# Mixer projections as three passes of split operands instead of fp32 matmuls

## The chip, the cores and the metric

The kernel runs on one core of a Trainium2 chip. The metric is the device time of one execution in microseconds (us), here as the median of three runs.

## The reference

The kernel is a trunk of two layers over 256 tokens of width 1024. Each layer has a mixer and a feed-forward part; the first layer's feed-forward is dense, the second's is a mixture of 8 experts with 2 per token.

```python
h = rms_norm(x, norm1_g)                       # 256 x 1024
p = h @ w_in                                   # columns: x (512), gate (512), q (512), k and v of three branches, gates
lru = gelu(gate) * rg_lru(conv(x_in))          # 512 wide, scanned over time
att = gates * (compressed, selected and window attention of 8 heads)    # 512 wide
x = x + concat(norm(lru), norm(att)) @ w_out
x = x + ffn(rms_norm(x, norm2_g))              # swiglu, dense in layer 0, experts in layer 1
```

The products with `w_in` and `w_out` are the ones that the change concerns.

## The kernel before, in words

All five engines run programs of their own that meet at semaphores; the order on each engine is the order of the code. Weights come through `ring`, three slots of 6144 columns: `freed` and `load` (L386, L395) say which semaphore a slot's next load waits for. The mixer has eight pieces: k (0), q (1), the rest of k, v and gates (2), the compression weights (3), x (4), gate (5), and w_out for attention (6) and for the LRU (7).

**Norm.** ACT sums the squares (`norm_root`), DVE scales the rows into `xn` (L965), TensorE (PE) transposes them, and ACT and DVE each copy four of the eight row blocks into `hT` (L644, L979).

**Projections.** `project` (L1430) has the rows of `hT` as stationary operand and 256, 512 or 280 columns of weights as moving one; `lru_project` (L1435) has the weights stationary and 256 tokens moving. Both are fp32 matmuls straight from `ring`. The x and gate projections are spread through the attention as filling.

**Attention.** Eight pairs i = 0 to 7 of heads and token halves pass through PE `score`, DVE `scores` (L1084), ACT `exps` (L757), DVE `normal` (L1093 to L1099), PE `turn`, copies by ACT and DVE (`turned`), PE `values`. In the same loop stand the LRU's gates (L1445), `att_out` (L774: ACT scales the attention's output into `mixA`, L776 squares it), and `out_part` (L1583), the products with w_out.

**LRU tail.** GpSimd (POOL) computes the input of the recurrence (L558 to L564), DVE scans it (L1181), POOL multiplies by the gate and squares (L572, L573), ACT scales into `mixT` (L824), PE sums the squares (L1654) and multiplies by w_out.

**Feed-forward.** Here the weights are already split: ACT rounds a unit of 1024 columns to fp32r (`wh`, L838 and L892), DVE subtracts it from the original (`wl`, L1223 and L1194), and PE makes three passes, high by high, low rows by high weights, and high rows by low weights (L1688, L1689, L1692 and L1782, L1784, L1787).

## Time and profile before

| what | value |
|---|---|
| median of 3 runs | 1290.17 us (1288.27 to 1290.18) |
| the profiled execution's own time | 1289.8 us |
| its span, first to last instruction | 1288.0 us |
| PE busy, matmuls | 1237.3 us (96%) |
| DVE busy | 938.8 us (73%) |
| ACT busy | 847.9 us (66%) |
| POOL busy | 139.8 us (11%) |
| first mixer, first product to first dense product | 21.05 to 169.29 us |
| dense part | 169.29 to 358.7 us |
| second mixer and routing | 370.57 to 522.71 us |
| experts | 522.71 us to the end |

A row of the timeline gives its start, its length, engine, line, operation, operands, shape and count; the bracket says how long the engine stood idle before it and what it waited for. An fp32 matmul is recorded as two instructions, so "x64" are 32 of them. The records overlap in length; the pace of a stream is the distance of starts.

### The profile page before, as it was taken

To read this page: it belongs to the slowest core of one execution; us is meant where nothing else is said; L and a number is where in the kernel's file an instruction comes from. 1 tells how busy PE (TensorE), PEld (TensorE's weight loads), DVE (VectorE), ACT (ScalarE), POOL (GpSimd) and SP (SyncE) were. 2 spreads that over 40 slices of the span, in tenths; PEclk is the share of its full clock that TensorE was granted. 3 is DMA by queue.
4 is the path that set the end of the run, shared out by engine and by line. 5 is a ranking of instruction groups with operands and counts; after the bars stand their busy time and mean duration, and the time that the engine had idled before them with its cause. 6 is when DMAs were issued, how large, how long until landed. Compare 5 with 4: busy or idle time off the path is not lost.

```text
span 1288.0 us, 18996 instructions
## 1 busy us (share of the span) xinstructions
PE 1237.3 (96%) x6560; PEld 1021.6 (79%) x6560; DVE 938.8 (73%) x1302; ACT 847.9 (66%) x1164; POOL 139.8 (11%) x124
## 2 busy tenths in 40 slices
PE   5999989999979999999999999999999999999996
PEld 4687489999966765888888888888888888888885
DVE  1266355555422855799999999998998998998995
ACT  3247254444421474778887887987887887888884
POOL 2004400000000063010110110200200200201000
PEclk9999979999989999999999999999999999999998
DMA  7551525555317316699999999999999999999993
GB/s 250 182 146 34 174 96 195 196 197 196 132 36 233 94 67 245 233 356 388 370 383 376 377 385 367 381 384 372 380 386 364 386 384 367 374 397 362 367 389 88
DMA packets 120174, 357.12 MB, mean 277 GB/s; under 512 B 5377, under 2 KB 30137, under 8 KB 120132
## 3 DMA queue, kind: packets, MB, share of 16 engines
q1 hardware_dynamic: 115168, 346.24, 72.8%
q0 software_dynamic: 2928, 10.03, 2.9%
q8 instruction: 27, 0.44, 0.1%
q10 hardware_dynamic: 2036, 0.29, 0.1%
q14 instruction: 15, 0.12, 0.0%
HBM read 350.23 MB, written 6.30 MB: 277 GB/s over the span
## 4 chain that ended last, share of the span: by engine, by line
issue 56%; PE 31%; POOL 5%; DVE 3%; ACT 3%; ACTq 1%; POOLq 0%; DVEq 0%
PE bank L1432 6%; PE bank L1702 5%; PE bank L1590 4%; PE bank L1688 3%; PE bank L1438 3%; PE bank L1692 3%; PE bank L1689 3%; POOL stamp L585 2%; POOL out_dram L610 1%; PE bank L1486 1%; POOL xrow L592 1%; DVE arena L1084 0%; ACT arena L757 0%; DVE wl L1194 0%; ACT arena L723 0%
## 5 line engine op out<-in xcount | busy, mean ns | idle before, releaser
L1194 DVE TENSOR_TENSOR wl<-ring,wh 128x1024 fp32r<-128x1024 f32 (+2 forms) x576 | 636.5, 1138 | 60.5 <-ACT wh L892 40.4
L892 ACT ACTIVATE wh<-ring 128x1024 fp32r<-128x1024 f32 (+2 forms) x576 | 559.5, 988 | 128.7 <-PE bank L1787 125.1
L1782 PE MATMUL bank<-wh,xgh 128*128 128x512 f32 (+1 forms) x768 | 227.2, 377 | 1.4 <-DVE xgl L1338 1.4
L1787 PE MATMUL bank<-wl,xgh 128*128 128x512 f32 (+1 forms) x768 | 225.0, 374 | 0.0
L1784 PE MATMUL bank<-wh,xgl 128*128 128x512 f32 (+1 forms) x768 | 223.9, 373 | 0.0
L1787 PEld LDWEIGHTS bank<-wl,xgh 128*128 128x128 f32 x768 | 135.3, 188 | 25.9
L1784 PEld LDWEIGHTS bank<-wh,xgl 128*128 128x128 f32 x768 | 134.9, 188 | 26.3
L1782 PEld LDWEIGHTS bank<-wh,xgh 128*128 128x128 f32 x768 | 134.3, 188 | 25.6 <-DVE xgl L1338 1.6
L1223 DVE TENSOR_TENSOR wl<-ring,wh 128x1024 fp32r<-128x1024 f32 x66 | 80.2, 1225 | 69.6 <-ACT wh L838 69.6
L838 ACT ACTIVATE wh<-ring 128x1024 fp32r<-128x1024 f32 x66 | 69.3, 1059 | 76.7 <-PE bank L1692 57.1
L1782 PE MATMUL bank<-wh,ehidTh 128*128 128x512 f32 x352 | 113.2, 395 | 0.0
L1787 PE MATMUL bank<-wl,ehidTh 128*128 128x512 f32 x352 | 111.2, 390 | 0.0
L1784 PE MATMUL bank<-wh,ehidTl 128*128 128x512 f32 x352 | 111.1, 389 | 0.0
L585 POOL TENSOR_TENSOR stamp<-ones 128x1 f32<-128x1 f32 x15 | 31.5, 2101 | 623.0 <-DVE yrow L1392 531.8
L1688 PE MATMUL bank<-ehidTh,wh 128*128 128x256 f32 x352 | 87.9, 287 | 2.6 <-DVE ehidTl L973 2.6
L1689 PE MATMUL bank<-ehidTl,wh 128*128 128x256 f32 x352 | 87.7, 286 | 0.0
L1784 PEld LDWEIGHTS bank<-wh,ehidTl 128*128 128x128 f32 x352 | 66.1, 188 | 13.9
L1787 PEld LDWEIGHTS bank<-wl,ehidTh 128*128 128x128 f32 x352 | 66.1, 188 | 13.9
L1432 PE MATMUL bank<-ring,hT 128*128 128x256 f32 (+2 forms) x256 | 72.8, 446 | 2.2 <-ACT hT L644 1.2
L1782 PEld LDWEIGHTS bank<-wh,ehidTh 128*128 128x128 f32 x352 | 63.9, 188 | 11.8
L1688 PEld LDWEIGHTS bank<-ehidTh,wh 128*128 128x128 f32 x352 | 68.7, 195 | 3.3 <-DVE ehidTl L973 3.0
L1432 PEld LDWEIGHTS bank<-ring,hT 128*128 128x128 f32 x256 | 49.6, 195 | 24.7 <-issue 16.7
(314 smaller groups left out, 1383.1 us busy)
## 6 DMA issues: line engine op xcount, KB each, us to landing
ring<-in_moe_w_gate_dram SPq DMA_DIRECT2D x32, 2048.0 KB, 8.6
ring<-in_moe_w_up_dram SPq DMA_DIRECT2D x32, 2048.0 KB, 8.9
ring<-in_moe_w_down_dram SPq DMA_DIRECT2D x32, 2048.0 KB, 9.3
ring<-in_moe_w_gate_dram SPq DMA_DIRECT2D x16, 1536.0 KB, 7.5
ring<-in_moe_w_up_dram SPq DMA_DIRECT2D x16, 1536.0 KB, 9.2
ring<-in_moe_w_down_dram SPq DMA_DIRECT2D x8, 3072.0 KB, 12.6
ring<-in_w_in_dram SPq DMA_DIRECT2D x8, 2048.0 KB, 7.9
ring<-in_ffn_w_gate_dram SPq DMA_DIRECT2D x11, 1024.0 KB, 5.5
```

The source lines that it names most:

```text
L585: pool.tensor_tensor(stamp[:, i:i + 1], ones[:, 0:1], ones[:, 0:1], ALU.mult)
L838: act.activation(dense_in(wh, n), dense_source(g, u), ACT.Copy).then_inc(S["dwh_ready"], 1)
L892: act.activation(unit_in(wh, u), unit_source(u), ACT.Copy).then_inc(S["wh_ready"], 1)
L1194: dve.tensor_tensor(unit_in(wl, u), unit_source(u), unit_in(wh, u).bitcast(F32), ALU.subtract)\
L1223: dve.tensor_tensor(dense_in(wl, n), dense_source(g, u), dense_in(wh, n).bitcast(F32), ALU.subtract)\
L1432: last = mm(o, hT[:, k, t * P:(t + 1) * P], w[:, k, lo:lo + n], start=(k == 0), stop=(k == KD - 1))
L1688: mm(o, h, dxh[:, 4 * kh + k, :], start=(kh == 0 and k == 0), stop=False, skip_group_check=True)
L1689: mm(o, h, dxl[:, 4 * kh + k, :], start=False, stop=False, skip_group_check=True)
L1702: last = mm(bank[4 + 2 * t + c][:, :], a[:, i % 4, t * P:(t + 1) * P], dense_in(b, n)[:, 0, c * 512:(c + 1) * 512], start=(i == 0 and a is ...
L1782: mm(b[:, 0:hi - lo], high, h[:, lo:hi], start=first, stop=False, skip_group_check=True)
L1784: mm(b[:, 0:hi - lo], low, h[:, lo:hi], start=False, stop=False, skip_group_check=True)
L1787: last = mm(b[:, 0:hi - lo], high, rest[:, lo:hi], start=False, stop=last_one, skip_group_check=True)
```

## The change

The products with `w_in` and `w_out` are made as the feed-forward's are. The weights of a mixer are cut into 28 units of 1024 columns (the four of piece 2 have 560): units 0 to 3 are k (M_K), 4 to 7 q, 8 to 11 the rest of k, v and gates (M_B), 12 to 15 x (M_X), 16 to 19 gate (M_G), 20 to 23 w_out for attention (M_A), 24 to 27 w_out for the LRU (M_L). `high_unit` is ACT's rounding of a unit, `rest_unit` the subtraction, by DVE, or by POOL for units 15 to 19. Four slots hold units; ACT may write unit n once PE is done with unit n - 4 (`munit_used`). The rows are split too: `hTh` by ACT and `hTl` by DVE, all eight blocks each, the attention's output into `mixAh` and `mixAl`, the LRU's into `mixTh` and `mixTl`.

`project` now takes one unit, that is two row blocks k of all columns, so k is the outer loop and several accumulators stay open. The ring is laid out anew: the mixer's pieces stand 4096 columns apart in its first two thirds, and three of the four unit slots lie in the last third; the FFN's second piece, which lies there, waits for the last product of the mixer (`room`). `freed` now names a piece's last subtraction. Some tiles of the arena overlap others that are dead by then. The norm's transposes of layer 0's feed-forward use banks 4 to 7, and the dense products wait for four blocks of `hTl` instead of all eight.

```diff
+M_K, M_Q, M_B, M_X, M_G, M_A, M_L, MIX_UNITS = 0, 4, 8, 12, 16, 20, 24, 28
+MSLOTS = 4
+POOL_UNITS = range(M_X + 3, M_A)
+MIX_AT = 4096
...
+        mixw = ring_scope.enter_context(nc.sbuf_tensor("mixw", [P, MSLOTS - 1, 2, D], F32R))
+        ring_scope.close()
         ring = sb("ring", [P, SLOTS, SLOT])
+        mixw3 = sb("mixw3", [P, 2, D], F32R)
...
+        def piece_range(p):
+
+            i = p % (MIX_PIECES + FFN_PIECES)
+            if i < MIX_PIECES:
+                return (i + 1) % SLOTS * MIX_AT, MIX_AT
+            return (0, 2, 1)[(i - MIX_PIECES) % SLOTS] * SLOT, SLOT
+
         def piece_at(p):
-            return ring[:, p % SLOTS, :]
+            a, n = piece_range(p)
+            return ring.rearrange("p s n -> p (s n)")[:, a:a + n]
+
...
+        def mix_source(l, n):
+
+            p = l * (MIX_PIECES + FFN_PIECES) + mix_piece(n)
+            i = n % 4
+            if n < M_X:
+                return ring3(p, KD, W_KW if n >= M_B else 512)[:, 2 * i:2 * i + 2, :]
+            return ring3(p, KD, 512)[:, :, i * P:(i + 1) * P] if n < M_A else ring3(p, 4, D)[:, i, :]
+
+        def rest_name(l, n):
+
+            if n in POOL_UNITS:
+                return "mwl_pool", len(POOL_UNITS) * l + n - POOL_UNITS[0] + 1
+            own = MIX_UNITS - len(POOL_UNITS)
+            return "mwl_ready", own * l + n + 1 - (len(POOL_UNITS) if n >= M_A else 0)
+
+        def high_unit(eng, l, n):
+
+            if n % 4 == 0:
+                wait_piece(eng, l * (MIX_PIECES + FFN_PIECES) + mix_piece(n))
+            used = MIX_UNITS * l + n - MSLOTS + 1
+            if n >= MSLOTS:
+                eng.wait_ge(S["munit_used"], used)
+            eng.activation(mix_shape(mix_high(n), n), mix_source(l, n), ACT.Copy).then_inc(S["mwh_ready"], 1)
+
+        def rest_unit(eng, l, n):
+
+            eng.wait_ge(S["mwh_ready"], MIX_UNITS * l + n + 1)
+            eng.tensor_tensor(mix_shape(mix_rest(n), n), mix_source(l, n), mix_shape(mix_high(n), n).bitcast(F32), ALU.subtract)\
+               .then_inc(S[rest_name(l, n)[0]], 1)
...
+            def room(p):
+
+                a, n = piece_range(p)
+                names = dict()
+                for q in range(max(p - 5, 0), p):
+                    b, m = piece_range(q)
+                    if q == p - SLOTS or (a < b + m and b < a + n):
+                        names.update(freed(q))
+                if a + n > SLOTS * MIX_AT and p < MIX_PIECES + SLOTS:
+                    names["munit_used"] = MIX_UNITS
+                for name, count in names.items():
+                    sp.wait_ge(S[name], count)
 
             def load(p, dst, src):
 
-                if p >= SLOTS:
-                    name, count = freed(p - SLOTS)
-                    sp.wait_ge(S[name], count)
+                room(p)
...
+                for n in POOL_UNITS:
+                    rest_unit(pool, l, n)
...
+                for n in range(3):
+                    high_unit(act, l, n)
                 norm_turned(2 * l, R_G1 + 8 * l)
...
+                for n in range(3, 7):
+                    high_unit(act, l, n)
+                act.wait_ge(S["munit_used"], MIX_UNITS * l + M_Q)
+                act.activation(kcraw, bank[4][:, :].rearrange("p (t d) -> p t d", t=NT), ACT.Copy).then_inc(S["kc_raw"], 1)
...
+                high_unit(act, l, 16)
...
+                high_unit(act, l, 17)
+                high_unit(act, l, 18)
...
                 exps(0)
                 lru_copied(1)
+                high_unit(act, l, 19)
...
+                    if i in (0, 1, 5, 6):
+                        high_unit(act, l, M_A + (0, 1, 0, 0, 0, 2, 3)[i])
...
+                high_unit(act, l, M_L)
+                high_unit(act, l, M_L + 1)
                 act.wait_ge(S["ysq_ready"], L)
                 for m in range(NC_LRU):
-                    act.activation(mixT[:, m, :], xc[:, m, :], ACT.Copy,
+                    act.activation(mixTh[:, m, :], xc[:, m, :], ACT.Copy,
                                    scale=par[:, R_OG + 8 * l + m:R_OG + 8 * l + m + 1]).then_inc(S["ymix_ready"], 1)
+                high_unit(act, l, M_L + 2)
+                high_unit(act, l, M_L + 3)
...
+                if n != 1:
+                    rest_unit(dve, n // 2, 0)
+                for k in range(KD):
+                    dve.wait_ge(S["hT_high"], KD * n + 2 * (k // 2 + 1))
+                    dve.scalar_tensor_tensor(hTl[:, k, :], bank[4 * (n % 2) + k // 2][:, (k % 2) * SEQ:(k % 2 + 1) * SEQ],
+                                             par[:, row + k:row + k + 1], hTh[:, k, :].bitcast(F32),
+                                             ALU.mult, ALU.subtract).then_inc(S["hT_rest"], 1)
+                    if n != 1 and k == 3:
+                        rest_unit(dve, n // 2, 1)
...
+                def att_out_rest(p):
+
+                    t = ROWS[p]
+                    dve.wait_ge(S["osq_done"], 2 * l + p + 1)
+                    for hh in range(HPG):
+                        g = R_OA + HPG * l + hh
+                        dve.scalar_tensor_tensor(mixAl[:, hh, t * P:(t + 1) * P], bank[4 + p][:, hh * P:(hh + 1) * P],
+                                                 par[:, g:g + 1], mixAh[:, hh, t * P:(t + 1) * P].bitcast(F32),
+                                                 ALU.mult, ALU.subtract).then_inc(S["att_rest"], 1)
...
+                    if i == 4:
+                        att_out_rest(0)
+                    if i in (2, 3, 5, 6):
+                        rest_unit(dve, l, M_A + (0, 0, 0, 1, 0, 2, 3)[i])
                     if i == 7:
                         inverse(1, 2, 3)
-                        x_add(0, 0, 0)
+                att_out_rest(1)
+                x_add(0, 0, 0)
                 dve.wait_ge(S["mult_ready"], L)
                 for m in range(NC_LRU):
                     dve.tensor_tensor_scan(tt[:, m, :], aa[:, m, :], ii[:, m, :], 0.0, ALU.mult, ALU.add)\
                        .then_inc(S["scan_ready"], 1)
                 x_add(0, 0, 1)
                 inverse(2, 3, 4)
+                rest_unit(dve, l, M_L)
+                rest_unit(dve, l, M_L + 1)
+                for m in range(NC_LRU):
+                    dve.wait_ge(S["ymix_ready"], 4 * l + m + 1)
+                    dve.scalar_tensor_tensor(mixTl[:, m, :], xc[:, m, :], par[:, R_OG + 8 * l + m:R_OG + 8 * l + m + 1],
+                                             mixTh[:, m, :].bitcast(F32), ALU.mult, ALU.subtract).then_inc(S["ymix_rest"], 1)
+                rest_unit(dve, l, M_L + 2)
+                rest_unit(dve, l, M_L + 3)
...
+                def project(n, outs):
+
+                    high, rest = mix_shape(mix_high(n), n), mix_shape(mix_rest(n), n)
+                    high_ready(n)
+                    for i in range(2):
+                        k = 2 * (n % 4) + i
+                        pe.wait_ge(S["hT_rest"], 2 * KD * l + k + 1)
+                        for h in (hTh, hTl):
+                            for o, t, lo, hi, first in outs:
+                                mm(o, h[:, k, t * P:(t + 1) * P], high[:, i, lo:hi], start=(first and k == 0 and h is hTh), stop=False,
+                                   skip_group_check=True)
+                    rest_ready(n)
+                    for i in range(2):
+                        k = 2 * (n % 4) + i
+                        for o, t, lo, hi, first in outs:
+                            last = mm(o, hTh[:, k, t * P:(t + 1) * P], rest[:, i, lo:hi], start=False, stop=(k == KD - 1),
+                                      skip_group_check=True)
+                    last.then_inc(S["munit_used"], 1)
...
+                for n in range(M_K, M_Q):
+                    project(n, [(bank[b][:, t * 256:(t + 1) * 256], t, lo, lo + 256, t == 0)
+                                for t in range(NT) for b, lo in ((4, 0), (5, 256))])
...
-                    mixed = (mixA, mixT)[part]
-                    for m in range(4):
-                        last = mm(bank[b][:, :], mixed[:, m, t * P:(t + 1) * P], wo[:, m, c * 512:(c + 1) * 512],
-                                  start=(m == 0), stop=(m == 3))
-                    last.then_inc(S[("outa_done", "outl_done")[part]], 1)
+                    n = (M_A, M_L)[part] + m
+                    b = bank[((c, 6 + c), (2 + c, c))[part][p]]
+                    ah, al = ((mixAh, mixAl), (mixTh, mixTl))[part]
+                    high_ready(n)
+                    mm(b[:, :], ah[:, m, t * P:(t + 1) * P], mix_high(n)[:, c * 512:(c + 1) * 512], start=(m == 0), stop=False)
+                    mm(b[:, :], al[:, m, t * P:(t + 1) * P], mix_high(n)[:, c * 512:(c + 1) * 512], start=False, stop=False)
+                    rest_ready(n)
+                    return mm(b[:, :], ah[:, m, t * P:(t + 1) * P], mix_rest(n)[:, c * 512:(c + 1) * 512], start=False, stop=(m == 3))
...
+                        for m in range(3):
+                            out_unit(0, m, 0, 0)
+                    if i == 7:
+                        out_unit(0, 3, 0, 0).then_inc(S["outa_done"], 1)
...
+                for m in range(4):
+                    pe.wait_ge(S["ymix_rest"], 4 * l + m + 1)
+                    for c in range(2):
+                        last = out_unit(1, m, 0, c)
+                        if m == 3:
+                            last.then_inc(S["outl_done"], 1)
...
+                            if n < 2:
+                                pe.wait_ge(S["hT_rest"], KD + 4 * kh + 4)
```

How the order on the engines changes, at three places. `arena` holds the mixer's temporary tiles, `nrm` the norms' inverse roots, and L369 in the new file is `rest_unit`, L364 `high_unit`.

ACT at the start of the first mixer, behind the parameters' preparation, before:

```order
L679 ACTIVATE sp<-sp 128x8
L680 ACTIVATE q<-par 128x2
L644 ACTIVATE hT<-bank,par 128x256 x4
L689 ACTIVATE arena<-bank 128x512
L692 ACTIVATE arena<-bank 128x2x128
```

and now:

```order
L764 ACTIVATE sp<-sp 128x8
L765 ACTIVATE q<-par 128x2
L364 ACTIVATE mixw<-ring 128x1024 x3
L730 ACTIVATE hTh<-bank,par 128x256 x8
L364 ACTIVATE mixw<-ring 128x1024 x4
L777 ACTIVATE arena<-bank 128x512
```

Three units of weights are rounded ahead of the rows, and ACT copies eight row blocks instead of four.

DVE in the attention loop between `scores` of pair 6 and `normal` of pair 6, before:

```order
L1084 ISA arena<-bank,biasU 128x128
L1084 ISA arena 128x1
L1093 RECIPROCAL arena<-arena 128x4
L1097 TENSOR_TENSOR arena<-arena 128x4
L1099 TENSOR_TENSOR arena<-arena 128x512
```

and now:

```order
L1190 ISA arena<-bank,biasU 128x128
L1190 ISA arena 128x1
L1222 SCALAR_TENSOR_TENSOR mixAl<-bank,par,mixAh 128x128 x4
L1199 RECIPROCAL arena<-arena 128x4
L1203 TENSOR_TENSOR arena<-arena 128x4
L1205 TENSOR_TENSOR arena<-arena 128x512
```

The rest of the attention's first output stands between the two.

DVE behind the loop, before:

```order
L1108 COPY arena<-bank 128x256 x2
L1126 RECIPROCAL arena<-arena 128x1
L1120 SCALAR_TENSOR_TENSOR xs<-bank,arena,xs 128x512
L1181 SCALAR_TENSOR_TENSOR arena<-arena 128x256 x4
L1120 SCALAR_TENSOR_TENSOR xs<-bank,arena,xs 128x512
L1126 RECIPROCAL arena<-arena 128x1
L1120 SCALAR_TENSOR_TENSOR xs<-bank,arena,xs 128x512 x2
```

and now:

```order
L1214 COPY arena<-bank 128x256
L1245 RECIPROCAL nrm<-nrm 128x1
L1222 SCALAR_TENSOR_TENSOR mixAl<-bank,par,mixAh 128x128 x4
L1239 SCALAR_TENSOR_TENSOR xs<-bank,nrm,xs 128x512
L1305 SCALAR_TENSOR_TENSOR arena<-arena 128x256 x4
L1239 SCALAR_TENSOR_TENSOR xs<-bank,nrm,xs 128x512
L1245 RECIPROCAL nrm<-nrm 128x1
L369 TENSOR_TENSOR mixw<-ring,mixw 128x1024 x2
L1313 SCALAR_TENSOR_TENSOR hTl<-arena,par,hTh 128x256 x4
L369 TENSOR_TENSOR mixw<-ring,mixw 128x1024 x2
L1239 SCALAR_TENSOR_TENSOR xs<-bank,nrm,xs 128x512 x2
```

The scan (L1181, now L1305) stands behind the rest of the attention's second output, and four subtractions of weights with four of rows stand ahead of the later additions to `xs`.

## Rows read from the trace of the kernel before

**Rows 1.** Windows: length, busy PE, PEld, DVE, ACT, POOL, then granted clock, DMA

```profile
98.00:104.00 6.00, 4.10 (x45) 3.07 (x42) 5.73 (x20) 3.24 (x11) 0.19 (x1) 1.00 0.00 0
131.00:143.00 12.00, 12.00 (x54) 6.33 (x51) 6.71 (x8) 5.73 (x11) 11.23 (x10) 1.00 0.30 111
159.00:163.00 4.00, 0.53 (x2) 0.18 (x1) 2.15 (x4) 2.98 (x5) 0.00 (x0) 0.77 0.68 206
169.00:176.00 7.00, 6.71 (x36) 6.71 (x36) 4.77 (x5) 1.11 (x2) 0.00 (x0) 0.58 0.03 11
508.00:516.00 8.00, 6.91 (x38) 6.71 (x38) 4.41 (x25) 5.08 (x9) 1.17 (x1) 0.58 0.84 332
```

**Rows 2.** Timeline of PE in the second mixer: products with w_in and w_out

```profile
370.57 14.05 PE L1432 MATMUL bank<-ring,hT 128*128 128x256 f32 x64 [1.02 <-issue]
384.90 21.45 PE L1432 MATMUL bank<-ring,hT 128*128 128x512 f32 x64
480.64 7.11 PE L1590 MATMUL bank<-ring,arena 128*128 128x512 f32 x16
489.29 10.55 PE L1590 MATMUL bank<-ring,hT 128*128 128x512 f32 x24
```

**Rows 3.** Timeline of PE: passes of the split products, 256 and 512 columns

```profile
340.94 1.12 PE L1692 MATMUL bank<-ehidTh,wl 128*128 128x256 f32 x8
341.90 0.28 PE L1688 MATMUL bank<-ehidTh,wh 128*128 128x256 f32 x1
...
541.04 0.61 PE L1782 MATMUL bank<-wh,xgh 128*128 128x512 f32 x2
541.49 0.62 PE L1784 MATMUL bank<-wh,xgl 128*128 128x512 f32 x2
```

**Rows 4.** Timeline of PE and ACT at the first mixer's start

```profile
15.81 4.03 PE L1408 MATMUL bank<-ident,xn 128*128 128x128 f32 x16 [4.33 <-DVE xn L965]
21.05 15.84 PE L1432 MATMUL bank<-ring,hT 128*128 128x256 f32 x64 [1.21 <-ACT hT L644]
...
19.43 1.57 ACT L644 ACTIVATE hT<-bank,par 128x256 f32<-128x256 f32 x4
```

**Rows 5.** Timeline of ACT and POOL, and groups of DVE: what a split costs

```profile
161.37 3.88 ACT L838 ACTIVATE wh<-ring 128x1024 fp32r<-128x1024 f32 x4
...
115.07 2.36 POOL L559 TENSOR_TENSOR arena<-arena 128x1024 f32<-128x1024 f32 x1
...
L1223 DVE TENSOR_TENSOR wl<-ring,wh 128x1024 fp32r<-128x1024 f32 x66 | 80.2, 1225 | 69.6 <-ACT wh L838 69.6
L973 DVE SCALAR_TENSOR_TENSOR ehidTl<-bank,par,ehidTh 128x256 fp32r<-128x256 f32 x8 | 3.2, 477 | 2.8 <-ACT ehidTh L844 2.8
```

**Rows 6.** Timeline of DVE and POOL at the second mixer's end

```profile
496.44 0.75 DVE L1120 SCALAR_TENSOR_TENSOR xs<-bank,arena,xs 128x512 f32<-128x512 f32 x1 [2.63 <-PE bank L1590]
497.11 4.57 DVE L1194 TENSOR_TENSOR wl<-ring,wh 128x1024 fp32r<-128x1024 f32 x2
497.34 3.26 POOL L577 TENSOR_TENSOR hrow<-xs,gain 128x1024 f32<-128x1024 f32 x1 [9.97 <-DVE xs L1120]
...
507.08 0.73 DVE L1120 SCALAR_TENSOR_TENSOR xs<-bank,arena,xs 128x512 f32<-128x512 f32 x1
```

**Rows 7.** Timeline of all engines, attention's end and LRU tail, first mixer

```profile
118.14 0.18 DVE L1093 RECIPROCAL arena<-arena 128x4 f32<-128x4 f32 x1 [3.42 <-ACT arena L757]
119.72 0.61 ACT L776 ACTIVATE arena<-bank 128x512 f32<-128x512 f32 x1
131.12 1.07 PE L1563 MATMUL bank<-arena 128*64 128x128 f32 x16
131.29 4.86 DVE L1181 TENSOR_TENSOR_SCAN arena<-arena 128x256 f32<-128x256 f32 x4
138.01 2.34 POOL L572 TENSOR_TENSOR arena<-arena 128x1024 f32<-128x1024 f32 x1
140.43 1.89 POOL L573 TENSOR_TENSOR arena<-arena 128x1024 f32<-128x1024 f32 x1
143.43 1.73 PE L1654 MATMUL bank<-ones,arena 128*128 128x1 f32 x15
```

More of the change, by code:

```diff
@@ L841, in _ @@
                         dense_high(n)
[L842 to L845 removed]
+                    norm_turned(1, R_G2)
                     for n in range(USLOTS, len(DUNITS)):
@@ L985, in _ @@
                 link(dve.memset(xpad[:, :, 0:3], 0.0))
+                for n in range(2, 7):
+                    rest_unit(dve, l, n)
                 def conv(half):
@@ L1017, in _ @@
                    .then_inc(S["k_ss"], 1)
+                for n in range(8, 11):
+                    rest_unit(dve, l, n)
                 q_sum(0)
                 q_sum(1)
+                rest_unit(dve, l, 11)
                 dve.wait_ge(S["q_root"], L)
@@ L1497, in _ @@
                     pe.wait_ge(S["bias_ready"], 4)
-                wait_piece(pe, p0 + 4)
-                for m in range(2):
-                    last = lru_project(p0 + 4, 4, m)
-                last.then_inc(S["lrux_done"], 1)
+                lru_project(M_X, 4)
+                lru_project(M_X + 1, 4)
                 pe.wait_ge(S["kn_ready"], 3 * L)
@@ L1645, in _ @@
                 pe.wait_ge(S["gate_ready"], 2 * L)
-                out_part(0, 0, 1)
+                for m in range(4):
+                    last = out_unit(0, m, 0, 1)
+                last.then_inc(S["outa_done"], 1)
                 out_sum(1)
-                for c in range(2):
-                    out_part(0, 1, c)
+                for m in range(4):
+                    for c in range(2):
+                        last = out_unit(0, m, 1, c)
+                        if m == 3 and c == 0:
+                            last.then_inc(S["outa_done"], 1)
+                    last.then_inc(S["munit_used"], 1)
                 pe.wait_ge(S["ysq_ready"], L)
@@ L1674, in _ @@
                             rows_turn(1, half, 6 + half)
-                    out_part(1, 1, c)
+                    for m in range(4):
+                        last = out_unit(1, m, 1, c)
+                        if c == 1:
+                            last.then_inc(S["munit_used"], 1)
+                        elif m == 3:
+                            last.then_inc(S["outl_done"], 1)
                 if l == 0:
                     norm_turn(2 * l + 1)
-                    pe.wait_ge(S["dx_ready"], KD)
                     for n, (g, u) in enumerate(DUNITS):
```

263 lines of the change are left out of this document (134 added, 129 removed).

## The prediction

> **What bounds the kernel now.** I read the busy times first, then PE's timeline through both mixers, then the other engines' timelines wherever PE waits. From the second mixer's end to the end of the program PE runs without a pause on split products, and nothing there changes, so whatever the mixers win or lose arrives in full at the end. In the mixers PE is nearly always busy too: the k, q and remaining projections are unbroken streams [rows 2]. But from turn 2 of the attention on it has gaps: in 98 to 104 us PE is busy 4.1 of 6 us and DVE 5.7 [rows 1]. There the chain runs over DVE and ACT, and PE's x and gate products merely fill. Behind the attention POOL is busy 11.2 of 12 us [rows 1]: its two last multiplications end at 142.3 us, and PE sums the squares at 143.4, straight behind its w_out products [rows 7]. So the LRU tail and PE arrive there together, with 1.1 us between them. That is what the whole forecast turns on: a faster PE gains up to the attention, and then meets two chains that the change makes longer.
>
> All numbers are against the profiled execution's own 1289.8 us, which is 0.4 below the median of the runs; the span is 1.8 shorter. About 0.2% (2.6 us) is what a measurement of this kernel tells from no change.
>
> **Price of a product.** 32 fp32 matmuls of 256 columns take 14.05 us, 0.439 each; of 512 columns 8 take 7.11 us, 0.889 each [rows 2]. One pass of split operands takes 0.96/8 = 0.12 us with 256 columns and 0.45/2 = 0.2275 with 512 [rows 3], so three passes are 0.36 and 0.683. A product falls to 0.82 and 0.77 of what it was, not to 0.75, because each pass pays its own start. The Trainium skill, FP8 and Floating Point Precision, section TensorE Precision Notes, has true fp32 as four passes; by three quarters of the rows above the k stage would fall by 3.5 us instead of 2.5, and all the products of one layer by 23 instead of 18.5. The rows decide.
>
> Per layer PE spends 14.05 (k), 21.4 (q and the rest), 64 x 0.439 = 28.1 (x, gate) and 32 x 0.889 = 28.4 (w_out), 92 us. After: 96 x 0.12 = 11.5; 48 x 0.2275 + 48 x 0.13 (280 columns, between the two prices) = 17.1; 192 x 0.12 = 23.0; 96 x 0.2275 = 21.8; together 73.4. If PE alone counted, 18.5 us per layer would go.
>
> **Splits.** ACT rounds a unit in 0.97 us (3.88/4), DVE subtracts in 1.22, POOL in 2.36 [rows 5]. A unit gives PE 2.7 to 2.9 us (1.56 for the four narrow ones, whose splits are also narrower), and four slots let ACT start three units ahead. In the k and q stages both engines are mostly idle, so I cost these splits at nothing; uncovered, a unit would cost up to 2.2 us.
>
> **Start, layer 0: +2.6.** ACT now rounds three units (2.9 us) before the rows, then two row blocks (0.8), then DVE's first rest (0.4): 19.43 + 4.1 = 23.6 us against 21.05 [rows 4]. Bounds: +1.5 (if the first pass starts with less) to +5 (if the weights land later than 19.4, which no row excludes).
> **k, layer 0: -2.0.** 15.84 [rows 4] is 1.8 longer than the same stream in layer 1 [rows 2]; I leave 2.3 of slow start: 15.84 to 13.8.
> **q and the rest: -4.3** in each layer (21.4 to 17.1).
> **Bias matmuls, layer 0: +1.5.** ACT copies them out after unit 15 and four small copies. Bounds 0 to 2.
> **x and gate up to the compressed scores: -2.0** in each layer. Five units save 40 x 0.079 = 3.2, of which I let 1.2 go to waits for DVE. Bounds 0 and 3.2.
> **Layer 1, start and k: -1.0 and -2.5.** PE waited 1.02 us behind the transposes for all eight blocks [rows 2] and now needs one or two. 14.05 to 11.5.
>
> Up to there layer 0 stands at -4.2 and layer 1 at -9.8.
>
> **POOL beside DVE: +2 per layer.** Where POOL multiplied 1024 columns, DVE's subtractions took 2.28 us each (4.57/2) [rows 6] instead of 1.22, and POOL's own op 3.26 instead of 2.36. The five POOL splits (11.8 us) fall beside DVE's convolution, `normal` of pair 0 and score work, which lie on the chain. Bounds: 0, and 3.5 if one 1.2 us product and the 2.4 us of convolution double. I take 2. The Trainium skill, GPSIMD Engine Reference, section Key points, says that GpSimd's SBUF interfaces are shared with VectorE and contended by its two-input instructions; that is the rule that speaks against giving units to POOL, and rows 6 agree.
>
> **Attention and LRU tail: +2.7 per layer.** DVE in the loop now waits, ahead of `normal` of pair 6, for ACT's square of the first output, which ends at 120.2 while `normal` started at 118.14 [rows 7]; with its own 1.1 us that is 3.1 late, and with the units 20 to 23 (1.22 each, two of them on a full DVE) I find the last attention output 1.5 later than 132.1 in layer 0's clock, the rest being absorbed by ACT, which was the bound there. Behind it the scan no longer starts at 131.3 but after ACT's outputs (1.6), their rest (1.1) and one addition (0.7): 133.6 + 3.4 = 137.0. Scan 4.9, POOL 4.2, and the sum of squares 1.7 [rows 7] set the first LRU product at 147.8 against 145.1. PE itself, with its attention products down to 2.7 + 0.8 + 5.5, would be done at 142.6. Bounds: -1.0 (PE sets it again) and +6 (nothing absorbed).
>
> **Clock: +2.3 per layer.** That leaves PE idle for 3.5 us. After 159.15 PE stood idle, and in 159 to 163 the granted clock was 0.77, then 0.58 over 169 to 176 [rows 1], which is the 1.2 GHz level for most of that stretch: 7 x 0.42 = 2.9 us lost. Bounds 0 and 2.9; I take 2.3, as the sum of squares runs in it.
>
> **LRU products: -3.1 in layer 0** (16 x 0.206, rounded down), **-1.6 in layer 1.** There only the first half counts: from the addition at 496.44 to the one at 507.08 [rows 6] DVE sets the pace, and the same instructions stand there after the change.
> **Dense start: -1.6.** PE waits for four rests of 0.4 us instead of eight.
>
> **Sum.** Layer 0: -4.2 + 2 + 2.7 + 2.3 - 3.1 - 1.6 = -1.9. Layer 1: -9.8 + 2 + 2.7 + 2.3 - 1.6 = -4.4. Together -6.3: **1283.5 us**. Loads I cost at nothing: the pieces are freed by splits, earlier than by products. The FFN's second piece now waits for the mixer's last product, but the norm and the first piece's four units cover its 3 MB; without that cover it would cost up to 5 us.
>
> **Rivals.**
> A, neither contention nor clock: the POOL splits hit DVE's idle moments and the gap before the LRU products stays short. For: PE's clock held 1.00 with 1.9 us of gaps in 98 to 104 [rows 1]. Then 1283.5 - 4 - 4.6 = 1275.
> B, PE sets everything: -37 us, 1253. Against: the gaps in 98 to 104 and POOL's 11.2 of 12 us [rows 1].
> C, slower: the clock falls already in the attention, where PE's fill-in products get shorter and its gaps longer, and comes back only in a long unbroken stream. The last two gate units and the w_out products of attention (5.8 + 10.9 us) would take twice as long, less some 7 us of waiting that absorbs them: +9.8 instead of +2.3 per layer, +15: 1298. It decides from a mean granted clock under about 0.7 between the gate units and the attention's output. For: 508 to 516, small matmuls in the routing, had 0.58 with PE busy 6.9 of 8 us; against: 1.00 in 98 to 104 [rows 1].
> D, the DVE waits pass on in full and contention is at its bound: +1.5 and +1.6 per layer more, 1290, no change.
>
> **Chances.** Forecast 0.45, A 0.22, B 0.06, C 0.13, D 0.14. The forecast's own bounds run from 1278 to 1288; a little of it touches no change. Faster 0.70, same 0.17, slower 0.13. The range takes in A with its own spread and D, and part of C: 1270 to 1295.
>
> **What would show it.** The k stage 11.5 us in layer 1, with splits never last; DVE's rest of the attention output waiting for ACT's square, and the scan starting some 3.4 us behind the last attention output; POOL's final multiplication the releaser of PE's sum of squares, PE idle 2 to 4 us there, and a granted clock under 1 in the LRU products; DVE subtractions or `normal` over 2 us beside POOL. I am wrong if PE waits for units in the projections, if the first LRU product follows PE's own work without idle time, or if the expert part changes by more than 1 us.

## The result, and the profile after

The changed kernel takes 1313.31 us (median of 4 runs, 1311.16 to 1316.95), the kernel before 1289.22 in the same session: a ratio of 1.019 (95% interval 1.0161 to 1.0219), slower by 24 us where 6 less were forecast. The profiled execution took 1316.95 us with a span of 1315.1, against 1289.8 and 1288.0: 27.1 us more, which is what the stretches below add up to. It was the slowest of the changed kernel's four executions, so the stretches add up to 3 us more than the difference of the medians. The forecast is the prediction's sum, cut at the same places; "keys" is the first product of the compressed keys, "scores" the first compressed score, "squares" the LRU's sums of squares on PE.

| stretch | before | after | difference | forecast |
|---|---|---|---|---|
| start to k, first mixer | 21.05 | 23.75 | +2.7 | +2.6 |
| k to keys | 41.03 | 39.77 | -1.3 | -4.8 |
| keys to scores | 26.61 | 32.18 | +5.6 | 0 |
| scores to squares | 54.74 | 64.01 | +9.3 | +2.7 |
| squares to k of the second mixer | 227.14 | 218.13 | -9.0 | -3.4 |
| k to keys | 35.70 | 30.16 | -5.5 | -6.8 |
| keys to scores | 26.59 | 31.11 | +4.5 | 0 |
| scores to squares | 54.73 | 64.95 | +10.2 | +2.7 |
| squares to the end (experts) | 800.4 | 811.0 | +10.6 | +0.7 |

Three things stand out: the two stretches before the compressed scores, the two attentions, and the experts, whose code is unchanged but for the tile that holds their rows (`hTh` instead of `xgh`).

**Clock.** Windows of the changed kernel, columns as in [rows 1]: length, busy PE, PEld, DVE, ACT, POOL, granted clock, DMA share.

```profile
58.00:66.00 8.00, 6.19 (x30) 3.35 (x32) 4.01 (x10) 3.44 (x7) 2.35 (x1) 0.57 0.13 49
96.00:102.00 6.00, 6.00 (x31) 5.10 (x30) 3.45 (x6) 0.90 (x3) 0.00 (x0) 0.55 0.01 3
138.00:144.00 6.00, 3.88 (x16) 2.05 (x16) 4.01 (x8) 3.38 (x6) 4.11 (x2) 0.75 0.00 0
144.00:150.00 6.00, 6.00 (x37) 4.99 (x37) 1.28 (x5) 2.98 (x7) 3.98 (x5) 0.69 0.92 293
162.00:168.00 6.00, 6.00 (x22) 4.75 (x21) 4.07 (x6) 1.44 (x3) 0.17 (x1) 0.76 0.07 22
```

Ahead of each stands an idle stretch of PE. Where the kernel before held 1.00 through the whole attention, this one runs parts of it at the 1.2 GHz level. Summing (1 - clock) x length over windows of 3 us from 24 to 200 and from 355 to 560 us gives 15.4 us lost before and 42.7 after; PE's idle time in the same windows grows from 25.1 to 49.3. These are measures of the same trouble, and part of the low clock falls into idle time, so they are not to be added up. Nor is one trace's sum exact: the four kernels of experiment 1, with the same instructions in the same order at other addresses, lost 27.2 to 42.7 us by the same count, with 50.0 to 55.1 us of idle time. The 27.2 belong to `all32`, whose PE waits as long ahead of the bias products as the changed kernel's and stays at 1.00 behind it:

```profile
59.05 1.12 PE L1628 MATMUL bank<-arena,flip 128*128 128x512 f32 x2 [2.77 <-ACT biasU L803]
...
58.00:66.00 8.00, 6.95 (x80) 5.55 (x81) 4.41 (x11) 3.38 (x8) 2.35 (x1) 1.00 0.05 17
```

Of the eight kernels that wait 2.6 to 3.0 us at this place, five were at the 1.2 GHz level behind it (from k to keys 39.6 to 40.2 us) and three were not (37.2 to 37.6). A wait of this length can be followed by either.

**POOL beside DVE.** Timelines of DVE and POOL ahead of the compressed scores, first mixer:

```profile
84.22 7.10 POOL L369 TENSOR_TENSOR mixw<-ring,mixw 128x1024 fp32r<-128x1024 f32 x3 [5.07 <-ACT mixw L364]
...
84.41 2.22 DVE L1254 COPY arena<-arena 32x64 f32<-32x64 f32 x1
86.56 4.92 DVE L1096 TENSOR_SCALAR arena<-arena,par 128x256 f32<-128x256 f32 x2
91.40 2.44 DVE L1099 SCALAR_TENSOR_TENSOR arena<-arena,par 128x256 f32<-128x256 f32 x6
```

POOL subtracts units 17 to 19 in one row from 84.22 to 91.3. A copy of 32x64 words and the two first steps of the convolution take one whole POOL instruction each, 2.2 to 2.5 us; as soon as POOL is through, six larger steps take 2.44 together. The slow ones in these rows have one input in SBUF, not two, but the six with two began only when POOL was through and show nothing of it. Later in the same trace a small instruction with two inputs waits as well:

```profile
130.58 2.40 POOL L648 TENSOR_TENSOR arena<-arena 128x1024 f32<-128x1024 f32 x1
...
131.55 1.45 DVE L1203 TENSOR_TENSOR arena<-arena 128x4 f32<-128x4 f32 x1
```

It ends with POOL's instruction; elsewhere it takes 0.17 us (at 138.28, for one). On the copy at 84.41 PE waits with score 1, behind it `normal(0)` and everything else.

**The attention's end**, first mixer, timelines of PE, ACT, DVE and POOL, as [rows 7]:

```profile
140.27 0.63 PE L1692 MATMUL bank<-ident,arena 128*128 128x128 f32 x4 [1.56 <-ACT arena L863]
...
139.80 0.38 ACT L863 ACTIVATE arena<-bank 128x256 f32<-128x256 f32 x1
...
148.72 1.13 DVE L1222 SCALAR_TENSOR_TENSOR mixAl<-bank,par,mixAh 128x128 fp32r<-128x128 f32 x4 [4.99 <-ACT arena L873]
150.43 3.85 DVE L1305 TENSOR_TENSOR_SCAN arena<-arena 128x256 f32<-128x256 f32 x4
...
156.90 2.76 POOL L659 TENSOR_TENSOR arena<-arena 128x1024 f32<-128x1024 f32 x1
...
159.71 2.05 PE L1813 MATMUL bank<-ones,arena 128*128 128x1 f32 x16 [2.90 <-POOL arena L659]
```

Turn 7 waits for ACT's copy of turn 6, DVE's rest of the output for ACT's square, the scan stands behind it, and PE stands 2.90 us ahead of the sums, as forecast. The wait at turn 7, and the half clock behind it, were not.

**Experts.** Groups of PE from 618 to 1218 us, shapes apart (count, busy time, mean ns of one), the kernel before first, where the stationary rows had tiles of their own (`xgh`), then the changed kernel, and its stream of gate and up matmuls:

```profile
L1782 PE MATMUL bank<-wh,xgh 128*128 128x512 f32 x529 | 174.6, 396 | 0.0
L1782 PE MATMUL bank<-wh,ehidTh 128*128 128x512 f32 x264 | 84.9, 396 | 0.0
...
L1948 PE MATMUL bank<-wh,hTh 128*128 128x512 f32 x492 | 165.2, 401 | 0.0
L1948 PE MATMUL bank<-wh,ehidTh 128*128 128x512 f32 x290 | 93.4, 395 | 0.0
...
637.26 0.63 PE L1950 MATMUL bank<-wh,hTl 128*128 128x512 f32 x2
637.73 0.63 PE L1953 MATMUL bank<-wl,hTh 128*128 128x512 f32 x2
638.19 0.63 PE L1948 MATMUL bank<-wh,hTh 128*128 128x512 f32 x2
```

PE is busy throughout and at full clock, but a gate or up matmul of 512 columns takes 4 to 5 ns longer. A pair of them starts 0.467 us behind the pair ahead of it, against 0.453 before.

### The profile page after: what moved, and what is told of

Read it like the earlier page. It is cut to its first block, busy times and chain, and to the rows that moved or that the text cites. A ratio compares the mean times of both kernels' runs of the same rounds, so it can differ in the third digit from the quotient of the medians.

```text
span 1315.1 us, 19841 instructions
## 1 busy us (share of the span) xinstructions
PE 1237.4 (94%) x6880; PEld 1051.9 (80%) x6880; DVE 1024.8 (78%) x1380; ACT 901.7 (69%) x1228; POOL 165.0 (13%) x134
## 4 chain that ended last, share of the span: by engine, by line
issue 57%; PE 24%; DVE 8%; ACT 5%; POOL 5%; ACTq 1%; DMA 1%; POOLq 0%; DVEq 0%
PE bank L1868 5%; PE bank L1858 3%; PE bank L1854 3%; PE bank L1855 3%; PE bank L1577 3%; POOL out_dram L696 1%; POOL stamp L671 1%; PE bank L1583 1%; POOL xrow L678 1%; ACT mixw L364 1%; DVE arena L1096 1%; DVE arena L1190 1%; ACT arena L854 1%; PE bank L1639 1%; DMA ring<-in_w_in_dram 1%
## 5 line engine op out<-in xcount | busy, mean ns | idle before, releaser
L1948 PE MATMUL bank<-wh,hTh 128*128 128x512 f32 (+1 forms) x768 | 230.6, 381 | 1.8 <-DVE hTl L1470 1.8
L1953 PE MATMUL bank<-wl,hTh 128*128 128x512 f32 (+1 forms) x768 | 227.2, 377 | 0.0
L1950 PE MATMUL bank<-wh,hTl 128*128 128x512 f32 (+1 forms) x768 | 227.0, 376 | 0.0
L1950 PEld LDWEIGHTS bank<-wh,hTl 128*128 128x128 f32 x768 | 135.5, 188 | 29.1
L1953 PEld LDWEIGHTS bank<-wl,hTh 128*128 128x128 f32 x768 | 135.3, 188 | 29.1
L1948 PEld LDWEIGHTS bank<-wh,hTh 128*128 128x128 f32 x768 | 134.0, 188 | 28.2 <-DVE hTl L1470 2.0
L1854 PE MATMUL bank<-hTh,wh 128*128 128x256 f32 x352 | 84.3, 280 | 1.1 <-DVE hTl L1073 1.1
L1855 PE MATMUL bank<-hTl,wh 128*128 128x256 f32 x352 | 84.1, 278 | 0.0
L369 DVE TENSOR_TENSOR mixw<-ring,mixw 128x1024 fp32r<-128x1024 f32 (+1 forms) x46 | 64.6, 1428 | 22.4 <-ACT mixw L364 22.0
L364 ACT ACTIVATE mixw<-ring 128x1024 fp32r<-128x1024 f32 (+1 forms) x56 | 54.7, 997 | 29.5 <-PE bank L1583 22.3
L1854 PEld LDWEIGHTS bank<-hTh,wh 128*128 128x128 f32 x352 | 66.4, 189 | 1.9 <-issue 1.5
```

Of the source, the lines that this page charges most:

```text
L364: eng.activation(mix_shape(mix_high(n), n), mix_source(l, n), ACT.Copy).then_inc(S["mwh_ready"], 1)
L369: eng.tensor_tensor(mix_shape(mix_rest(n), n), mix_source(l, n), mix_shape(mix_high(n), n).bitcast(F32), ALU.subtract)\
L1854: mm(o, h, hTh[:, 4 * kh + k, :], start=(kh == 0 and k == 0), stop=False, skip_group_check=True)
L1855: mm(o, h, hTl[:, 4 * kh + k, :], start=False, stop=False, skip_group_check=True)
L1948: mm(b[:, 0:hi - lo], high, h[:, lo:hi], start=first, stop=False, skip_group_check=True)
L1950: mm(b[:, 0:hi - lo], low, h[:, lo:hi], start=False, stop=False, skip_group_check=True)
```

## The experiments

**1. Alignment.** A 16-byte tile `nrm` had moved ahead of the constants and occupied 32 bytes, so everything allocated behind it shifted by 32 bytes. Four kernels shift it otherwise:

```
align64: nrm = sb("nrm", [P, 16])                      # was [P, 4]
all32:   nrm [P, 4] moved ahead of hTh
units32: align64, and a tile [P, 4] ahead of wh
units64: align64, and a tile [P, 16] ahead of wh
```

> The square sums' tile nrm is padded from 16 to 64 bytes a partition, so that every tile behind it (the expert units' high and rest, among others) starts 32 bytes earlier or later, as in the kernel before; nothing else. In the changed kernel two gate or up matmuls of 512 columns take 0.467 us in the expert part, against 0.453 before, and the part from the first expert matmul on is 9 us longer although PE is busy throughout. Theory 'alignment' (the streamed units and the stationary rows stand differently within 64 bytes): 0.453 again, expert part -9, total 1304. Rival 'place' (the rows now stand in another, far tile): 0.467 stays, total 1313.

> nrm is allocated ahead of the row halves hTh and hTl instead of behind them, so that they too are shifted by 32 bytes and stand within 64 bytes as the units do. Theory 'alignment', in the form that only the difference between the two operands counts: 0.453 us a pair, total 1304. In the form that the streamed units must start at a multiple of 64: 0.467 stays, and the down matmuls (0.453 now, both operands shifted) speak against it already. Theory 'place': 0.467, total 1313.

> The changed kernel with nrm padded as in align64, but 32 bytes put in ahead of the expert units' tiles wh and wl alone, so that only these two (and the small tiles behind them) are shifted. Theory 'the streamed units' start counts': gate and up matmuls at 0.467 us a pair again, expert part 811 us from the last sums of squares to the end (802 with all aligned, 811 in the changed kernel). Rival 'another shifted tile does it' (the ehid tiles, the bias, the arena): 0.453 and 802.

> nrm padded as in align64 and 64 bytes ahead of wh and wl, so that these start at 64 modulo 128 while hTh and ehidTh start at 0 (in the kernel before and in align64 both operands agree modulo 128, in all32, units32 and for gate and up of the changed kernel they don't; each pair of 512 columns took 0.453 us where they agree and 0.467 where not). Theory 'both operands' starts must agree modulo 128': gate, up and down all at 0.467, 814 us from the last sums of squares to the end. Rival 'each must be a multiple of 64': 0.453 and 802.

The groups of the same stretch, `align64` first, then `units32`:

```profile
L1948 PE MATMUL bank<-wh,hTh 128*128 128x512 f32 x502 | 165.9, 396 | 0.0
L1948 PE MATMUL bank<-wh,ehidTh 128*128 128x512 f32 x290 | 93.4, 395 | 0.0
```
```profile
L1949 PE MATMUL bank<-wh,hTh 128*128 128x512 f32 x484 | 161.8, 399 | 0.0
L1949 PE MATMUL bank<-wh,ehidTh 128*128 128x512 f32 x294 | 96.2, 401 | 0.0
```

| kernel | start modulo 128: hTh, ehidTh, wh | gate/up pair, down pair (us) | squares to end | median us |
|---|---|---|---|---|
| before (rows in xgh) | 64, 64, 64 | 0.453, 0.453 | 800.4 | 1289.9 |
| align64 | 0, 0, 0 | 0.454, 0.453 | 802.0 | 1309.4 |
| changed | 0, 96, 96 | 0.467, 0.453 | 811.0 | 1313.3 |
| all32 | 32, 96, 96 | 0.467, 0.453 | 811.7 | 1313.2 |
| units64 | 0, 0, 64 | 0.458, 0.458 | 807.6 | 1306.2 (one run) |
| units32 | 0, 0, 32 | 0.467, 0.467 | 814.7 | 1323.6 (one run) |

The starts are counted from the sizes of the tiles in the order of allocation. A pair is fast exactly where the stationary and the streamed tile agree modulo 128; a multiple of 64 is not enough (`units64`), and the place of the tile is not it (`align64`). Of what I had written down, 'place' fell with `align64`, the difference modulo 64 with `all32`, and 'the streamed units must start at a multiple of 64' with the down pairs, fast at 96 and 96. How far they are apart does not give the cost: 64 bytes are 0.458 at 0 and 64, and 0.467 at 32 and 96 (`all32`). Why is open. The dense part goes the other way. Groups of PE from 200 to 340 us, of the kernel before, the changed one and `units64`:

```profile
L1688 PE MATMUL bank<-ehidTh,wh 128*128 128x256 f32 x269 | 66.0, 283 | 0.0
...
L1855 PE MATMUL bank<-hTl,wh 128*128 128x256 f32 x272 | 65.0, 278 | 0.0
...
L1855 PE MATMUL bank<-hTh,wh 128*128 128x256 f32 x265 | 62.0, 276 | 0.0
```

A matmul of 256 columns takes 283 ns in the kernel before and in `align64`, 281 in `units32`, some 279 in the changed kernel and in `all32`, and 276 in `units64`; from the first dense product to k the changed kernel takes 194.9 us, `align64` 198.2 and `units64` 191.9. So `align64` gains 9 us in the experts and gives back 3.4 between squares and k: 1309.4 us, 4 less.

**2. POOL's share.** `dve_rests` gives units 15 to 19 to DVE:

```
-POOL_UNITS = range(M_X + 3, M_A)
+POOL_UNITS = range(0)
+    rest_unit(dve, l, 15)   # behind 14; 16 behind kcn_ready, 17 behind normal(0), 18 and 19 at turns 0 and 1
```

> The rests of units 15 to 19 go from POOL to DVE, which does them one by one behind the keys, the compressed keys, normal(0) and turns 0 and 1. Theory 'POOL stalls DVE': the copy ahead of the compressed keys falls from 2.22 us to under 0.3, the two first steps of the convolution from 4.9 to 0.7; against that stand five subtractions of 1.2 us on DVE, so the compressed scores start 3 to 5 us earlier in each layer and the total falls by 6 to 10: 1305. Rival 'DVE is full anyway': what is won is spent, 1311 to 1316. Rival 'clock': the low granted clock at 84 to 102 us stays and the time with it, 1311 to 1314.

```profile
81.19 0.18 DVE L1255 COPY arena<-arena 32x64 f32<-32x64 f32 x1
81.30 1.21 DVE L369 TENSOR_TENSOR mixw<-ring,mixw 128x1024 fp32r<-128x1024 f32 x1
82.44 0.72 DVE L1096 TENSOR_SCALAR arena<-arena,par 128x256 f32<-128x256 f32 x2
```

This is DVE's timeline at the same place: 0.18 and 0.72 us, with an additional subtraction between them. From keys to scores it takes 25.98 and 25.99 us in the two layers, against 32.18 and 31.11: 6.2 and 5.1 us were POOL's, net of the work that DVE took over. (One of the 6.2 belongs to that one trace: the kernels of experiment 1, with the same POOL splits, take 30.9 to 31.2 us there in both layers.) The total is 1309.1, 4 less. Of the 8.3 us won by the first scores, 2.4 are the clock between k and keys, where nothing was changed, and only 4.5 are left at k of the second mixer, since the first mixer's LRU products stand at the 1.2 GHz level for longer (a granted clock of 0.50 from 153 to 159 us).

**3. Order at the attention's end**, `tail`:

```
 DVE: rest_unit 22, 23: from turns 5, 6 to behind turn 7; scan ahead of att_out_rest(1)
 PE:  out_unit(0, 2, 0, 0), out_unit(0, 3, 0, 0): behind compressed_values(1)
```

> Order alone, in three places: DVE subtracts units 22 and 23 behind turn 7 instead of ahead of the last normalizations, PE takes the products of these two units behind the attention's output, and DVE's scan stands ahead of the rest of the attention output. Theory 'order': turn 7 no longer waits (2 to 3 us), the scan starts at the end of turn 7's copies instead of 7 us later, the first LRU product is 4 to 5 us earlier in each layer: total 1304. Rival 'PE and its clock': PE gets no filler at turns 6 and 7, the granted clock falls further and the attention's end comes no earlier: 1311 to 1316.

It took 1313.8 us: nothing. Timelines of PE and ACT:

```profile
139.64 1.09 PE L1694 MATMUL bank<-ident,arena 128*128 128x128 f32 x4 [3.26 <-ACT arena L863]
...
135.23 1.04 ACT L364 ACTIVATE mixw<-ring 128x1024 fp32r<-128x1024 f32 x1
136.77 1.28 ACT L917 ACT_TABLE_LOAD   x1
138.06 1.06 ACT L917 ACTIVATE arena<-arena 128x1024 f32<-128x1024 f32 x1
139.17 0.37 ACT L863 ACTIVATE arena<-bank 128x256 f32<-128x256 f32 x1
```

DVE was free 3 us earlier, but turn 7 waits for ACT, which rounds a unit, copies, loads a table and takes the root before it copies turn 6. PE, now without filler, idled 3.26 us and did turn 7 and the values at half clock.

**4. No splits there at all**, `outfp32`:

```
-    mm(ah, high); mm(al, high); mm(ah, rest)         # out_unit, units 20 to 27
+    mm(mixA or mixT in fp32, ring piece in fp32)     # no high, no rest, no rest of the outputs
```

> The changed kernel with the w_out products as before (one fp32 product from the ring, attention and LRU outputs kept whole): no splits of units 20 to 27, no rests of outputs on DVE. PE gets 6.6 us a layer more, 3.3 of it in the LRU products. From turn 5 to the first LRU product the changed kernel takes 33.5 us in layer 0, before 26.6. Theory 'splits at the attention's end': these 7 us come back in each layer, less 3.3 for longer LRU products: 1306. Rival 'PE there is not hidden': 6.6 more a layer and nothing back, 1322. Rival 'clock': longer fp32 fillers keep the clock up, with the 7 us and another 2 to 3 a layer: 1301.

1301.3 us, 12 less, although PE has more to do. From scores to squares it takes 56.6 and 57.9 us, against 64.0 and 65.0. From turn 5 to the first LRU product the first mixer takes 26.1 us (127.29 to 153.34), before 26.6, changed 33.5. ACT's copy of turn 6 starts at 135.28 instead of 139.80, and PE has no recorded wait from turn 5 to the first LRU product.

**5. Adding up**, `combo1` (align64, dve_rests, and unit 7's rest ahead of the copies of keys and values) and `combo2` (with `tail`):

> Three changes together: nrm padded (units at their old alignment), rests of units 15 to 19 on DVE, and the rest of unit 7 ahead of the copies of keys and values on DVE, so that the transfer of the x weights is issued 2 us or more earlier in layer 0. If the three add: -9 (alignment) -7 (no POOL splits) and -1 to -3 for the x units no longer waiting for their transfer in layer 0: 1295. If the clock takes back what the order gives: 1300.

> The same as combo1, with the order of the attention's end as in tail (rests 22 and 23 behind turn 7, scan ahead of the rest of the output). In tail the sums of squares of the LRU came no earlier than in the changed kernel counted from the attention's turns. Theory 'clock': same as combo1 within 3 us. Theory 'order', now that DVE is not stalled: 3 to 4 us less a layer, 1288.

1296.9 and 1298.7 us. The first is 16 under the changed kernel; the order of `tail` again brings nothing. In `combo1` the stretch from k to keys is 36.0 us in the first mixer, 5.0 under before, where 4.8 were forecast. The x weights are issued at 40.92 instead of 46.50 us and PE waits 0.88 us for the bias instead of 3.02. But `all32` and `dve_rests`, without this order, take 37.2 and 37.4 with the clock at 1.00: of the 3.7 us that `combo1` wins on the changed kernel, 1.3 are the order, and 2.4 are the clock, which in some kernels stayed up without it.

**6. A fourth pass**, `fourpass`, adds the product of both rests to every unit:

> The changed kernel with a fourth product (rest of the rows by rest of the weights) in every mixer unit: TensorE is given back some 6 us per layer in k, q and the rest, 7.7 in x and gate, 7.3 in the w_out products (each pass 0.12 or 0.2275 us), 23 a layer, 46 in all; nothing else changes. Theory 'gaps and clock': in the changed kernel PE stands idle 49 us in the two mixers (25 before) and loses 43 us to a granted clock under full (15 before), so the time saved came back as waits and half clock; then the fourth pass costs only its share in the unbroken streams (k, q, rest, LRU products, 9 to 11 a layer), less 5 to 10 us of clock regained: total 1323 to 1332. Rival 'PE pays in full': +40 or more, 1353 and up.

1334.5 us: 21 more for 46 us of PE time. That is a little above the range written down, and far under what PE's full price would give. Its attention (scores to squares) has 6.5 us more of PE's work in each layer, an estimate: 24 passes at 0.12 and 16 at 0.2275 us. It takes 60.5 and 63.6 us, where the changed kernel and the four of experiment 1 take 62.8 to 64.5 and 61.3 to 65.0. So a pass more cost nothing there. The clock loses 23.1 us, against 27.2 to 42.7 in those five; with `all32` so near, this says little on the clock by itself.

**7. Hybrids and fillers.** `hyb_all` is combo1 and outfp32; `hyb_att` keeps the LRU's w_out split. The others add PE products on constants, into PSUM that nobody reads: `warm` is `hyb_att` with 24 behind the dense part and 10 ahead of the LRU's sums in both layers, `final2` is `hyb_all` with the 24 alone, `final1` has further ones in the first attention stages, and `before_warm` is the kernel before with the 24.

```
+    for _ in range(24): mm(bank[0][:, 256:384], ones, ones)   # ahead of norm_turn(2)
```

> combo1 with all w_out products in fp32 as in outfp32. combo1 was 16 us and outfp32 12 us below the changed kernel. If they add, 1285, below the kernel before. If both only gave DVE room at the same place, 1293.

> combo1 with the attention's w_out products (units 20 to 23) in fp32 and the LRU's (24 to 27) still split; their first two highs are made at turns 5 and 6 and the rests behind the last turn, where DVE was idle for 5 us. Theory 'splits at the attention's end': the 7 us between turn 5 and the LRU products come back as in outfp32, and the LRU products keep their 3.3 us in layer 0 and about half of it in layer 1: 3 to 5 us under hyb_all. Rival: the rests of the LRU outputs and units cost on DVE what the products save: equal to hyb_all.

> hyb_att with products whose result nobody reads put into two idle stretches of PE: 24 fp32 products of 128 columns (some 5 us at full clock) behind the dense part, where PE waits 6.7 us for the norm, and 10 (some 2 us) ahead of the LRU's sums of squares in both layers. Theory 'an idle PE costs clock': k of layer 1 and the first LRU products no longer run at the 1.2 GHz level; 2 to 3 us less at k, up to 1.5 at each LRU stage: total 3 to 5 us under hyb_att. Rival 'the fall has another cause': the same half clock at the same places and a total equal or up to 3 us above.

> hyb_all with the 24 unread products behind the dense part alone: k of layer 1 at full clock, the half clock of some 9 us there gone: 1281 to 1283 against hyb_all's 1286.5.

> hyb_all (k, q, rest, x and gate split, all rests on DVE, w_out in fp32, tiles aligned) with unread fp32 products of 128 columns in four idle stretches of PE: 24 behind the dense part, 10 ahead of the transpositions of the dense part, 4 ahead of the compressed keys' transposition and 5 ahead of the compressed scores in each layer. hyb_all lost 25 us of PE time to the granted clock. From warm: 4 to 5 us for the first. Theory 'an idle PE costs clock': another 1 to 3 us in layer 0's attention, 1 to 2 at the dense start: 1277 to 1280. Rival 'a filler delays the work behind it': those at the compressed scores cost up to 2 us a layer: 1283.

> The kernel before the change with the same 24 unread products behind the dense part. There the clock was back at k's first product, so only the transpositions can gain: 0 to -1.5 us, 1288 to 1290. If it gains as much as warm did over hyb_att at that place (3 to 4 us), the filler's worth has nothing to do with the change.

| kernel | median us | against before (95%) |
|---|---|---|
| hyb_all | 1286.54 | 0.9974 (0.9965 to 0.9984) |
| hyb_att | 1291.97 | 1.0018 (1.0008 to 1.0028) |
| warm | 1284.26 | 0.9957 (0.9943 to 0.9972) |
| final2 | 1282.45 | 0.9947 (0.9933 to 0.9961) |
| final1 | 1281.72 | 0.9944 (0.9930 to 0.9957) |
| before_warm | 1288.49 | 0.9994 (0.9985 to 1.0003) |

`hyb_all` is 26.8 us under the changed kernel, nearly the 16.4 of `combo1` and the 12.1 of `outfp32` together, and 3 under the kernel before. Windows at k of the second mixer, `hyb_att` (k starts at 371.7) and `warm` (367.1):

```profile
365.00:368.00 3.00, 0.09 (x1) 0.09 (x1) 1.07 (x3) 2.97 (x6) 0.00 (x0) 0.50 0.00 0
368.00:371.00 3.00, 2.81 (x13) 2.52 (x14) 2.26 (x4) 3.00 (x6) 0.00 (x0) 0.50 0.01 3
371.00:374.00 3.00, 3.00 (x16) 3.00 (x15) 3.00 (x7) 2.83 (x6) 0.00 (x0) 0.50 0.00 0
```
```profile
361.00:364.00 3.00, 1.63 (x16) 1.44 (x14) 1.03 (x3) 2.97 (x6) 0.00 (x0) 1.00 0.00 0
364.00:367.00 3.00, 2.13 (x16) 1.70 (x16) 2.25 (x4) 3.00 (x6) 0.00 (x0) 1.00 0.01 3
367.00:370.00 3.00, 2.94 (x24) 2.97 (x25) 3.00 (x7) 2.54 (x6) 0.00 (x0) 1.00 0.00 0
```

With the filler the clock stays at 1.00, and the fillers together bring 7.7 us, more than the 3 to 5 written down. The 24 alone bring some 3.5 us (`final2` against `hyb_all`, each by its ratio to the kernel before). The same filler in the kernel before brings 0.5, within its interval of nothing: there the clock was back at k's first product (1.00 from 370 us). `hyb_att` against `hyb_all` shows that the LRU's split costs 5 us, not gains: its squares come 2.5 us later in the first layer and 2.1 more in the second (k to squares 117.8 against 115.7), and its LRU products run at half clock. `final1` moved a low stretch of the clock from 87 us to 99 us rather than removing it, and is equal to `final2` within 0.7 us. They are 6.5 and 7.2 us faster than the kernel before.

## Why the prediction was wrong

**Prices.** Right: a pass at 0.12 and 0.2275 us, the start at +2.7, q and the rest. From k to keys of the second mixer -5.5 came for -6.8: k started at the 1.2 GHz level (0.50 from 370 to 379 us), which the forecast had not; with the filler ahead of it `warm` takes 29.28 us there, `hyb_att` 30.44.

**k to keys, first mixer (-4.8, came -1.3).** The term "loads cost nothing" missed. The x piece waits for unit 7's rest on DVE, which stands behind the copies of keys and values; it was issued at 46.50 and ACT had its first unit only at 54.52. ACT copies the bias behind those units, and PE waited for it, then ran to 66 us at 0.57 (the first window above):

```profile
54.52 2.95 ACT L364 ACTIVATE mixw<-ring 128x1024 fp32r<-128x1024 f32 x3 [2.35 <-DMA ring<-in_w_in_dram]
...
59.81 3.78 PE L1628 MATMUL bank<-arena,flip 128*128 128x512 f32 x4 [3.02 <-ACT biasU L803]
```

Of the missing 3.5 us the wait itself was some 1.3 (`combo1`) and the clock behind it 2.4 (`all32`, `dve_rests`); the forecast had neither.

**POOL beside DVE (+2, bounds 0 to 3.5; came 6.2 and 5.1).** That POOL's splits would hold up DVE on the chain was right, the size and the victims were wrong. I priced a slowdown by a factor of two from [rows 6]; what happens is that DVE's instruction lasts until POOL's ends, however short it is itself, so three in a row cost three times 2.4 us. That this falls on one-input copies too was left out of the sum. The Trainium skill, SBUF — State Buffer, section SBUF: two separate sides, has the pair of ports as an exclusive lock held for the whole instruction; the rows above agree: 2.22 and 2 x 2.46 us beside POOL, 0.18 and 2 x 0.36 without. The other term of this stretch, x and gate at -2.0, came to -0.6: without POOL's splits `dve_rests` takes 25.98 us from keys to scores, the kernel before 26.61.

**Attention and LRU tail (+2.7, came +9.3 and +10.2).** The waits named were there: DVE for ACT's square, the scan behind it (3.5 us behind the attention's output, as forecast), PE idle 2.90 us. In the first layer turn 5 starts 32.4 us behind the first compressed score instead of 29.9, with the clock at half from 96 to 102 us, and from turn 5 to the squares it is 31.6 us instead of 24.9. Missed was ACT as the bound of turn 7, with unit highs of 1.05 us in its queue ahead of the copies of the turns (`tail`), and PE at half clock behind that wait. `outfp32`, without the w_out splits, gives 7.4 and 7.0 of the 9.3 and 10.2 back; how much of it is the queue and how much the clock stays open.

**Clock (+2.3 per layer).** I put the loss behind the attention only and gave rival C 0.13. The clock fell at more places than C named: bias, compressed scores, turns 6 and 7, first LRU products, k of the second mixer. C itself did not come about: its condition, a mean clock under 0.7 from the gate units to the attention's output, was met only in parts, and it said 1298. The fillers show the link from idle time to clock at k of the second mixer and price it, 3.5 us; at the other places it is not isolated. No single step decided alone: in medians, POOL's splits on DVE bring 4 us, aligned tiles 4, and w_out in fp32 12.

**Squares to k (-3.4, came -9.0).** Up to the first dense product -2.6 came, where the terms say -2.4. From there to k it is 201.3 to 194.9 us: 3.4 are the alignment (`align64` takes 198.2), 1.3 the shorter wait ahead of k (-1.0 forecast), and 1.7 are left for the dense part's start, which ran at 0.50 from 162 to 174 us before and is at 1.00 now from its first product at 183 us. I had not counted that.

**Experts (I allowed 1 us, came +10.6).** Alignment, 9 us of it. Neither the prediction nor any rival had it; the instructions of that part are the same, only addresses changed.

## What to carry to other kernels

Work taken off an engine that is the bound in streams but a filler elsewhere pays only in the streams: here the split was worth it for w_in and not for w_out, and each edit has to be judged by stage. Before an idle engine is given work, look at whose ports it takes, for how long one instruction lasts, and which short instruction on the critical chain stands beside it. Compare tile addresses before and after a change in allocation, and where PE must wait, look at the clock behind the wait: a product that nobody reads can be cheaper than the wait.

## What the hardware showed that was not expected

- A pair of split matmuls of 512 columns took 0.453 us where both operands' tiles start alike modulo 128 bytes, 0.458 at 0 and 64 (one run), and 0.467 at 0 and 32, 0 and 96, or 32 and 96. At 256 columns it was the other way: 283 ns alike, 279 to 281 at the last three, 276 at 0 and 64.
- A DVE copy of 64 columns took 2.22 us beside a POOL subtraction, 0.18 without.
- Behind a wait of 2.6 to 3.0 us at one place PE was at the 1.2 GHz level in five kernels and at full clock in three.
- 24 unread fp32 products of 128 columns in a wait of 6.7 us kept the granted clock at 1.00, where without them it stood near 0.50 for 9 us.
